# Last layer of a two-block transformer kernel: residual rows as rounded plus low parts, and the last norm of one token tile on three engines

**Profiler page.** The page is one execution under the profiler, slowest core; times in us unless marked ns, Lnnn a source line. Parts: engine busy times, 40 slices in busy tenths (PEclk is TensorE's granted clock), DMA queues, the critical chain, the costliest instruction groups (busy, mean ns, idle before and its releaser), DMA issues.

```text
span 1367.4 us, 18658 instructions
## 1 busy us (share of the span) xinstructions
PE 1309.5 (96%) x6684; PEld 1085.4 (79%) x6684; DVE 881.9 (64%) x1383; ACT 736.4 (54%) x1107; POOL 638.9 (47%) x512
## 2 busy tenths in 40 slices
PE   7999999999998999999999999999989999899997
PEld 4778787899886788888787787888868877788885
DVE  6684873345343565223678667888868867788777
ACT  5343444444464544445566428666745663567664
POOL 3898888988858699999400420000051034000000
PEclk9999999999999999999999999999999999999999
DMA  9867468646444555555532008879755200588782
GB/s 375 312 262 305 157 243 292 242 182 245 187 154 142 167 185 188 197 191 183 203 127 81 1 21 315 313 289 336 281 186 182 94 31 1 222 316 293 283 312 97
DMA packets 45496, 280.03 MB, mean 205 GB/s; under 512 B 5565, under 2 KB 8893, under 8 KB 13918
## 3 DMA queue, kind: packets, MB, share of 16 engines
q1 hardware_dynamic: 38434, 263.82, 53.3%
q10 hardware_dynamic: 6974, 15.05, 3.1%
HBM read 274.66 MB, written 4.19 MB: 204 GB/s over the span
## 4 chain that ended last, share of the span: by engine, by line
PE 74%; DVE 11%; POOL 5%; DVEq 3%; ACT 3%; issue 2%; DMA 1%; ACTq 1%; SPq 0%; POOLq 0%
PE AC L1302 9%; PE AC L1304 9%; PE AC L1303 9%; PE G L1302 8%; PE G L1304 8%; PE G L1303 8%; POOL w_lo L721 5%; PE T L1492 2%; PE G L1492 2%; DVE w_lo L2172 2%; DMA w_raw<-w_stream 1%; PE G L1340 1%; PE G L1339 1%; PE G L1338 1%; PE T L1493 1%
## 5 line engine op out<-in xcount | busy, mean ns | idle before, releaser
L721 POOL TENSOR_TENSOR w_lo<-w_raw,w_hi 128x512 fp32r<-128x512 f32 (+1 forms) x470 | 610.5, 1334 | 332.5 <-ACT w_hi L784 321.0
L784 ACT ACTIVATE w_hi<-w_raw 128x1024 fp32r<-128x1024 f32 x444 | 467.0, 1058 | 392.1 <-PE AC L1304 172.4
L2172 DVE TENSOR_TENSOR w_lo<-w_raw,w_hi 128x1024 fp32r<-128x1024 f32 x228 | 275.7, 1224 | 52.6 <-ACT w_hi L784 44.7
L1302 PE MATMUL AC<-w_hi,yT_hi 128*128 128x512 f32 x368 | 145.3, 395 | 0.9 <-POOL w_lo L721 0.9
L1304 PE MATMUL AC<-w_hi,yT_lo 128*128 128x512 f32 x368 | 142.7, 388 | 0.0
L1303 PE MATMUL AC<-w_lo,yT_hi 128*128 128x512 f32 x368 | 142.5, 387 | 0.0
L1302 PE MATMUL G<-w_hi,arena_r 128*128 128x512 f32 x320 | 128.2, 401 | 4.3 <-DVE w_lo L3042 2.2
L1304 PE MATMUL G<-w_hi,arena_r 128*128 128x512 f32 x320 | 125.1, 391 | 0.0
L1303 PE MATMUL G<-w_lo,arena_r 128*128 128x512 f32 x320 | 124.7, 390 | 0.0
L1302 PE MATMUL G<-w_hi,xT 128*128 128x512 f32 (+1 forms) x240 | 98.5, 410 | 5.4 <-DVE xT L2324 2.1
L1302 PE MATMUL AC<-w_hi,xT 128*128 128x512 f32 x240 | 98.4, 410 | 3.4 <-POOL w_lo L721 3.4
(11 more groups left out here) (514 smaller groups left out, 2539.5 us busy)
## 6 DMA issues: line engine op xcount, KB each, us to landing
w_raw<-w_stream SPq DMA_DIRECT2D x148, 1024.0 KB, 5.0
w_raw<-w_expert SPq DMA_DIRECT2D x94, 1024.0 KB, 5.3
arena<-w_stream SPq DMA_DIRECT2D x8, 512.0 KB, 13.3
mod<-rows ACTq DMA_DIRECT2D x2, 2048.0 KB, 9.5
rel_scratch<-arena ACTq DMA_DIRECT2D x1, 3072.0 KB, 12.5
w_raw<-w_expert SPq DMA_DIRECT2D x4, 512.0 KB, 4.4
mod<-rows ACTq DMA_DIRECT2D x3, 476.0 KB, 4.1
x_sb<-x SPq DMA_DIRECT2D x1, 1024.0 KB, 8.8
```

Of the source, the lines that this page charges most:

```text
L721: i = pool.tensor_tensor(w_lo[:, k % SLOTS, cols], w_raw[:, raw, cols], w_hi[:, k % SLOTS, cols].bitcast(F32), ALU.subtract)
L784: act.activation(w_hi[:, k % SLOTS, :], w_raw[:, raw, :], ACT.Copy).then_inc(hi_ready, 1)
L1302: pe.matmul(out, xh, wh, start=start, stop=False)
L2172: dve.tensor_tensor(w_lo[:, k % SLOTS, :], w_raw[:, k % RAW, :], w_hi[:, k % SLOTS, :].bitcast(F32), ALU.subtract).then_inc(lo_ready, 1)
```

**Timings so far.**

- median of 3 runs: 1368.72 us (1368.62 to 1371.56)
- profiled execution: 1369.16 us
- its span, first to last instruction: 1367.4 us
- mean granted TensorE clock: 0.994
- busy: PE, DVE, ACT, POOL: 96%, 64%, 54%, 47%

**Task.**

```
for l in range(DEPTH_2):
    ...
    x = _layernorm(DEEPNORM_ALPHA * x + mix, ln1_g[l], ln1_b[l])
    ffn = _hier_moe(x, router_group_w[l], router_group_b[l], router_expert_w[l], router_expert_b[l],
                    expert_w_gate[l], expert_w_up[l], expert_w_down[l])
    x = _layernorm(DEEPNORM_ALPHA * x + ffn, ln2_g[l], ln2_b[l])
return x
```

**Patch.** Two parts, both in the last layer only.

1. PE no longer adds ALPHA times the float32 rows by one float32 matmul to a bank. ACT first multiplies `x_sb` by ALPHA in place (two copies of 128x1024), drains, and rounds it to `xa_hi` (four copies of 128x512); POOL subtracts to get `xa_lo` (four); and `add_rows` becomes two fp32r matmuls with the plain identity. ACT does all six copies in the loop's turn for visit 13, after that turn's roundings and ahead of `out_hi(0)`.
2. For token tile 0 DVE still subtracts the mean and multiplies by the gain (now into SBUF) and takes the reciprocal, and then goes on to token tile 1. ACT multiplies by the reciprocal (two copies of 128x512 with a scale for each partition) and POOL adds the bias into `x_sb` (two). SP waits for POOL for the first tile and for DVE for the second.

```diff
@@ gpsimd, at the end
+            for i in range(HALVES * TOK):
+                t, cols = i // HALVES, slice(i % HALVES * NT, (i % HALVES + 1) * NT)
+                pool.wait_ge(sexp_ready, LAYERS * 2 * SH + i + 1)
+                pool.tensor_tensor(xa_lo[:, t, cols], x_sb[:, t, cols], xa_hi[:, t, cols].bitcast(F32), ALU.subtract).then_inc(sw_ready, 1)
+            for c in range(HALVES):
+                cols = slice(c * NT, (c + 1) * NT)
+                pool.wait_ge(sexp_ready, LAYERS * 2 * SH + HALVES * TOK + c + 1)
+                pool.tensor_tensor(x_sb[:, 0, cols], x_centred[:, cols], row2["ln2_b"][:, cols], ALU.add).then_inc(x_ready, 1)
@@ scalar, loop over visits
                         his(k + 7, k + 10 if v + 2 < VISITS else k + 8, n)
+                    if l == LAYERS - 1 and v == VISITS - 3:
+                        for tk in range(TOK):
+                            act.wait_ge(x_rows, tk + 1)
+                            act.activation(x_sb[:, tk, :], x_sb[:, tk, :], ACT.Copy, scale=ALPHA)
+                        act.drain()
+                        for i in range(HALVES * TOK):
+                            tk, cols = i // HALVES, slice(i % HALVES * NT, (i % HALVES + 1) * NT)
+                            act.activation(xa_hi[:, tk, cols], x_sb[:, tk, cols], ACT.Copy).then_inc(sexp_ready, 1)
                     if v == LAST_VISIT[0]:
                         out_hi(0)
...
                 root(r + 6, var[0])
+            act.wait_ge(centred_ready, 1)
+            for c in range(HALVES):
+                cols = slice(c * NT, (c + 1) * NT)
+                act.activation(x_centred[:, cols], x_centred[:, cols], ACT.Copy, scale=var[0]).then_inc(sexp_ready, 1)
             root(R_LAYERS + LAYERS * LR, var[1])
@@ tensor, add_rows
-                        pe.matmul(AC[:, 2 * t + c, :], alpha_i[:, :], x_sb[:, t, c * NT:(c + 1) * NT], start=False, stop=False)
+                        pe.wait_ge(sw_ready, LAYERS * 2 * SH + HALVES * t + c + 1)
+                        for rows in (xa_hi, xa_lo):
+                            pe.matmul(AC[:, 2 * t + c, :], ident_x[:, :], rows[:, t, c * NT:(c + 1) * NT], start=False, stop=False)
@@ vector, last norm
-                    if t == 0:
+                    if t == 0 and l + 1 < LAYERS:
                         ln_var(0)
                         normed(r + 6, 0, "ln2_g", "ln2_b", x_ready, src=summed)
+                    elif t == 0:
+                        ln_var(0)
+                        for c in range(HALVES):
+                            dve.scalar_tensor_tensor(x_centred[:, half(c)], AC_tok[:, 0, half(c)], mv[:, 0, 0:1], row2["ln2_g"][:, half(c)], ALU.subtract, ALU.mult)
+                        dve.wait_ge(std_ready, r + 6 + 1)
+                        dve.reciprocal(var[0], var[0]).then_inc(centred_ready, 1)
...
-            normed(R_LAYERS + LAYERS * LR, 1, "ln2_g", "ln2_b", x_ready, src=AC_tok)
+            normed(R_LAYERS + LAYERS * LR, 1, "ln2_g", "ln2_b", x2_ready, src=AC_tok)
```

More of the change, by code:

```diff
@@ L256, in program @@
         yT_lo = sb("yT_lo", [P, 4, S], F32R)
-        alpha_i = sb("alpha_i", [P, P])
+        ident_x = sb("ident_x", [P, P], F32R)
         x_sb = sb("x_sb", [P, TOK, D])
@@ L275, in program @@
         raw_landed = [sem("raw_landed%d" % s) for s in range(RAW // PIECE)]
+        x_rows = sem("x_rows")
+        centred_ready = sem("centred_ready")
         c_loaded = sem("c_loaded")
@@ L521, in program @@
         xk_hi, xk_lo = [arena_r[:, a:a + TOK * D].rearrange("p (t n) -> p t n", t=TOK) for a in (10240, 10240 + TOK * D)]
+        xa_hi, xa_lo = [arena_r[:, a:a + TOK * D].rearrange("p (t n) -> p t n", t=TOK) for a in (4096, 4096 + TOK * D)]
+        x_centred = arena[:, 8192:8192 + D]
         ffn_a, moe_h = [arena[:, a:a + 2 * DE].rearrange("p (i n) -> p i n", i=2) for a in (14336, 14848)]
@@ L706, in _ @@
                     cols = slice(b * NT, (b + 1) * NT)
-                    sp.wait_ge(x_ready, HALVES * (LAYERS * TOK + t) + b + 1)
+                    sp.wait_ge((x_ready, x2_ready)[t], HALVES * LAYERS * TOK + b + 1)
                     sp.dma_start(A["out"][0, t * P:(t + 1) * P, cols], x_sb[:, t, cols]).then_inc(out_stored, 16)
@@ L1012, in _ @@
                 his(k + 5, k + 8)
-            act.activation(alpha_i[:, :], ident[:, :], ACT.Copy, scale=ALPHA)
+            act.activation(ident_x[:, :], ident[:, :], ACT.Copy)
             act.wait_ge(ang_ready, 1)
@@ L3097, in full_rows @@
                         dep()
-                        dve.tensor_tensor(x_sb[:, t, half(c)], x_sb[:, t, half(c)], row2[name][:, half(c)], (ALU.mult, ALU.add)[name == "ln1_b"])
+                        i = dve.tensor_tensor(x_sb[:, t, half(c)], x_sb[:, t, half(c)], row2[name][:, half(c)], (ALU.mult, ALU.add)[name == "ln1_b"])
+                        if l == LAYERS - 1 and step % 4 == 3:
+                            i.then_inc(x_rows, 1)
                 def out_lo(i):
```

**Forecast.** PE's list, at work for 96% of the span, was taken as the bound almost everywhere; +4.7 + 0.7 - 0.4 - 1.5 = +3.5 us gave a forecast of 1372.2 us, range 1369.8 to 1374.4.

**Effect.** New time over old: 1.0025, so close to no change.

| | before | changed |
|---|---|---|
| median | 1369.66 us (8 runs, 1366.54 to 1371.72) | 1373.12 us (8 runs, 1371.81 to 1373.80) |
| ratio, 95% interval | | 1.0025 [1.0014, 1.0036] |
| profiled execution | 1369.16 us | 1372.95 us |
| its span | 1367.4 us | 1371.2 us |

The change costs 0.25%, about 3.4 us. The page's first line hardly moved: PE has 1.4 us less to do and the span is 3.8 us longer, so PE waits more.

What follows compares the result with a forecast made beforehand.

Steps and rivals of the forecast that it cites:

- the clock's term: Behind PE's gap before 14a: granted clock falls to its lower level, costing between 0.4 and 1.65 us, taken as +0.7.
- PE's wait for 14a: Ahead of 14a's first matmul: PE waits for `yT_lo`, 3.2 us without POOL in the way, 3.6 late with it.
- The copies: ACT's list ahead of `out_hi(0)`: six copies with their drain take 4.1 us and move everything behind them by that.
- the 0.1 for the drain: Between ACT's multiplying and rounding copies: 0.1 us added as an estimate, since no row shows the drain alone.
- Rival 2: ACT's list between roundings of visit 13 and 14a: six copies hidden, only -1.9 left, 1366.8 us; chance 0.10.
- POOL in the way: DVE's subtractions beside POOL's `xa_lo`: 0.45 more on 14a, 1.07 on 14b; visit 15's transpose +4.7 instead of +3.2.
- +4.9: Transpose of visit 15: sum by the skill page's exclusion rule for DVE and POOL, in place of +4.7.
- rival 1: Stall before 14a without the clock's fall: +2.8 with POOL in the way, +1.3 without; 1371.5 or 1370.0 us; chance 0.25.
- a gap of 3.4 is beyond all three, so I expect the fall: PE's gap before 14a: longer than earlier gaps of 1.85 and 1.84 (clock fell) and 1.59 (pace kept).
- `add_rows`: On PE at the end: each of four gives 0.40 us, only `add_rows(0, 0)` ahead of 15a counts, -0.4.
- Part 2: Shared last norm: second tile's statistics start right behind the first reciprocal, PE ready by 1357.9; -1.5 us.

Runs made afterwards that it cites:

- copies alone: Kernel before plus ACT's six copies at the change's place, into buffers nothing else reads, no POOL work, no new matmul; ratio 1.0043 to the kernel before.
- POOL later: The change, but POOL makes the second half of `xa_lo` only after DVE's last subtraction of a weight unit; ratio 1.0030 to the kernel before.
- part 2 alone: The change with the residual put back to the float32 matmul, so only the shared last norm stays; ratio 1.0000 to the kernel before.
- part 1 without stall: The change with ACT's copies moved into its idle time in visits 11 and 12 and both last norms on DVE; ratio 1.0007 to the kernel before.
- part 1 alone: The change with the last norm back on DVE, so only the split residual rows stay, copies where the change puts them; ratio 1.0036 to the kernel before.
- the change again: The changed kernel measured and profiled once more, unaltered (its second profile); ratio 1.0020 to the kernel before.
- copies early: The whole change, but ACT's six copies stand between roundings of visits 11 and 12, in its idle time; ratio 0.9992 to the kernel before.

**Why the prediction was right, and where its steps were off.**

The forecast was 1372.2 us, slower; it came to 1373.12 us, with the kernel before at 1369.66 instead of the 1368.72 that the forecast counted from. Both comparisons put it slower than before with intervals clear of 1; 1.0025 lies just above the 0.2% that the prediction took for the least that can be told, and 1.0020 on it. That the two medians differ by 3.46, so close to the forecast of +3.5, is in part luck, since the clock's term below came out right in no profile.

- **PE's wait for 14a: right.** PE stands 3.38 us, put down to `yT_lo`, against some 3.4, and 14a comes 3.53 late against 3.6. The copies took 4.15 against 4.1. No row of before showed the 0.1 for the drain; here the first rounding starts 2.05 us behind the first copy, 0.17 more than two steps of 0.94. The copies alone make PE stand 3.18, against the 3.2 forecast without POOL. Rival 2, hidden copies, fell with that run.
- **POOL in the way: right in kind, too dear.** 14a's subtraction lost 0.20 instead of 0.45, the pair of 14b and 15a 0.76 instead of 1.07. So T moved by 4.23 instead of 4.7. One step was different: the prediction let T wait for the product of visit 15, and it came right behind 14b's matmuls, whose operand was late (the chain above). The 1.22 of the earlier trace rows is no time beside a busy POOL, for it was taken at 26.85 us and POOL's first subtraction after it starts at 29.37; as the undisturbed time it is right. The Trainium skill, page "SBUF — State Buffer", section "Who interferes with whom", has these two instructions exclude each other, from which the prediction estimated +4.9. The delay is real here, as POOL later shows (0.95 us on the product), but T moved by less than that estimate.
- **The clock: +0.7 was the wrong size in every profile.** Of the five profiles with the gap, it cost T nothing in one and 1.7 to 1.9 in four. In the first profile of the change the clock stayed at 1.0, which is the first case of rival 1 (+2.8; the stretch gave +2.56). In the second it fell, and the stretch came to 31.30 - 26.82 = +4.5. The forecast of +3.5 lies between the two, and so do the two comparisons, with about 3.4 and 2.7. What failed is the step "a gap of 3.4 is beyond all three, so I expect the fall": the fall comes in some executions only, and where it came it cost more than twice the 0.7 (in the second profile of the change the clock was down for some 7 us, where the earlier trace rows has 3.3).
- **`add_rows`: the size right, one attribution wrong.** 0.46 a pair, and 0.35 of 0.40 arrived at the first statistics. But the two of token tile 1 were put at 0, and they are worth 0.83, because without them DVE waits for PE in the second tile. The sum did not suffer, since part 2's -1.5 already reckoned with the new, shorter matmuls of that tile.
- **Part 2: -1.32 instead of -1.5.** The 0.20 that DVE still waits for PE is what is missing; the prediction had PE ready 0.6 us ahead of DVE. It counted 12 matmuls from 1355.05, but 14 stand in PE's list from there: the first two belong to the second half of token tile 0. That is 0.46 more. The first tile was stored in time, as forecast: POOL's additions ended at 1366.93, before DVE's last two at 1368.67.

Parts 1 and 2 are thus not additive. In the stretch, part 2 alone gains 0.47 and a part 1 without stall gains 0.0; together, well placed, they gain 1.73. The ratios (1.0000, 1.0007 and 0.9985) agree with that within their intervals. As placed in the change, the stall of 4.23 us takes back all of that and more.

**What to carry to other kernels.**

In an engine's in-order list, new work costs by what stands behind it, not by the engine's idle share: six copies on an engine that is busy for 54% of the span stopped PE for 3.4 us, and the same copies spread over earlier visits left the transpose of visit 15 where it was. Look in the timeline for a place where that engine waits. If the new work also sets a second engine going beside one that others wait for, as the copies set POOL going beside DVE, do it in small portions with pauses between. Two edits at a kernel's end can each be worthless alone, because each exposes the wait that the other removes, so test them together as well as apart.

**What was not expected of the hardware.**

In or right behind nearly the same gap of PE (3.2 to 3.4 us) the granted clock fell to 0.5, the lower level of 1.2 GHz, in four profiles of five (part 1 alone, copies alone, POOL later, the change again) and stayed at 1.0 in one, the first profile of the change. The same kernel did both, with 14a at 8.97 and 8.98. It was down for some 3 us in two of them and some 7 us in the other two, and delayed T by 1.7 to 1.9 us. In the seven other profiles, in which PE had no such gap, it stayed at 1.0 up to PE's last matmul. What decides in a given execution was not found. The Trainium skill, page "TensorE: Matmul & The Clock Gate", Part 1, says that the window in which the chip judges PE's activity runs freely and does not start with the kernel, so that one kernel can differ from run to run. No run here shows that window; the two profiles of the change agree with the variation.

POOL's four subtractions, beside a busy DVE, took 6.00 us in the change and 7.36 in copies early, where two beside an idle DVE took 2.53 in POOL later. In the change DVE's subtractions beside them lost 0.20 and 0.76. Both sides of such a pair of engines lose.
